# One layer of a hybrid decoder on eight cores: tables and constants later in the load stream, another order of gate/up work, residuals from the split inputs, convolution on ScalarE and VectorE

**Profiler page.** How to read it: one execution, slowest core, us unless ns; L and a number is a source line. 1 busy time by engine, 2 the same in 40 slices (tenths; PEclk the granted TensorE clock), 3 DMA queues, 4 the chain that set the end, 5 groups by cost and what they waited for, 6 DMA issues and landing times.

```text
span 341.9 us, 5496 instructions; the slowest of 8 cores (333.5 to 341.9 us)
## 1 busy us (share of the span) xinstructions
PE 318.9 (93%) x2193; PEld 295.4 (86%) x2193; DVE 258.4 (76%) x343; ACT 214.1 (63%) x315; POOL 48.2 (14%) x53
## 2 busy tenths in 40 slices
PE   6988599999999999999998999997999999999990
PEld 5877599999999999999997998567988888888870
DVE  2453667776668766996779998779899987888834
ACT  4351655566655565954566968585898767777720
POOL 0000000000002000041135596840100000000000
PEclk9699699999999999999999999998999999999996
DMA  7999999997619995799620696688499999996001
GB/s 189 212 288 300 340 334 343 337 323 247 213 67 323 326 323 177 281 365 334 227 117 1 220 357 287 246 225 308 146 319 324 339 341 345 335 357 251 17 0 33
DMA packets 16353, 86.48 MB, mean 253 GB/s; under 512 B 2612, under 2 KB 5116, under 8 KB 6532
## 3 DMA queue, kind: packets, MB, share of 16 engines
q1 hardware_dynamic: 16328, 86.14, 74.8%
HBM read 84.98 MB, written 1.15 MB: 252 GB/s over the span
## 4 chain that ended last, share of the span: by engine, by line
PE 69%; DVE 12%; POOL 5%; SPq 5%; DMA 5%; issue 2%; ACT 1%; POOLq 0%; DVEq 0%; ACTq 0%
PE banks L500 28%; PE banks L502 12%; PE banks L507 9%; PE banks L508 9%; PE banks L506 9%; DVE w_lo L1055 6%; DMA w_raw<-in_weights 5%; POOL taps L1459 4%; SPq L426 3%; SPq L450 1%; DVE x_hl L1174 1%; DVE x_res L1182 1%; ACT w_hi L822 1%; SPq L445 1%; DVE row_stats L1315 1%
## 5 line engine op out<-in xcount | busy, mean ns | idle before, releaser
L1055 DVE TENSOR_TENSOR w_lo<-w_raw,w_hi 128x1024 fp32r<-128x1024 f32 x152 | 179.4, 1228 | 42.1 <-ACT w_hi L822 42.1
L822 ACT ACTIVATE w_hi<-w_raw 128x1024 fp32r<-128x1024 f32 x152 | 151.4, 1050 | 27.2 <-PE banks L508 10.5
L500 PE MATMUL banks<-x_hl,w_hi 128*128 128x392 f32 x368 | 114.0, 379 | 10.6 <-DVE w_lo L1055 5.3
L502 PE MATMUL banks<-x_hl,w_lo 128*128 128x196 f32 x368 | 95.1, 258 | 0.0
L500 PEld LDWEIGHTS banks<-x_hl,w_hi 128*128 128x128 f32 x368 | 72.0, 196 | 13.5 <-issue 5.9
L502 PEld LDWEIGHTS banks<-x_hl,w_lo 128*128 128x128 f32 x368 | 73.2, 199 | 0.0
L500 PE MATMUL banks<-h_hl,w_hi 128*128 128x392 f32 x176 | 51.4, 364 | 0.0
L506 PE MATMUL banks<-w_hi,x_hi 128*68 128x256 f32 x176 | 50.1, 285 | 0.0
L507 PE MATMUL banks<-w_lo,x_hi 128*68 128x256 f32 x176 | 50.0, 284 | 0.0
L508 PE MATMUL banks<-w_hi,x_lo 128*68 128x256 f32 x176 | 50.0, 284 | 0.0
L502 PE MATMUL banks<-h_hl,w_lo 128*128 128x196 f32 x176 | 44.4, 252 | 0.0
(11 more groups left out here) (184 smaller groups left out, 349.6 us busy)
## 6 DMA issues: line engine op xcount, KB each, us to landing
w_raw<-in_weights SPq DMA_DIRECT2D x76, 1024.0 KB, 10.3
w_raw<-in_weights SPq DMA_DIRECT2D x8, 256.0 KB, 8.9
w_raw<-in_weights SPq DMA_DIRECT2D x2, 512.0 KB, 11.0
x_res<-in_x_t SPq DMA_DIRECT2D x4, 196.0 KB, 5.4
norm_rows<-in_last_norm SPq DMA_DIRECT2D x1, 544.0 KB
bias_dram<-bias_row SPq DMA_DIRECT2D x1, 512.0 KB
bias<-bias_dram SPq DMA_DIRECT2D x4, 96.0 KB
out_y<-z_rows SPq DMA_DIRECT2D x2, 136.0 KB
```

Source lines behind the costliest of these rows:

```text
L500: nc.tensor.matmul(out[:, 0:2 * w], part(w_hi, n, at), both, start=start, stop=False)
L502: return nc.tensor.matmul(out[:, 0:w], part(w_lo, n, at), hi, start=False, stop=stop)
L822: nc.scalar.activation(w_hi[:, n % SLOTS, at], raw(n)[:, at], ACT.Copy).then_inc(hi_ready, 1)
L1055: nc.vector.tensor_tensor(w_lo[:, n % SLOTS, at], raw(n)[:, at], w_hi[:, n % SLOTS, at].bitcast(F32), ALU.subtract).then_inc(lo_dve, 1)
```

**Timings so far.**

| what | before |
|---|---|
| time, median of 3 runs | 343.94 us |
| time of the profiled execution | 343.96 us |
| its span on the slowest core, core 7 | 341.9 us |
| spans of the eight cores | 333.5 to 341.9 us |
| busy on core 7: TensorE, VectorE, ScalarE, GpSimd | 318.9, 258.4, 214.1, 48.2 us |
| DMA | 86.48 MB, mean 253 GB/s |

**Task.**

```python
def swiglu(x, wg, wu, wd):
    return (jax.nn.silu(x @ wg) * (x @ wu)) @ wd

def short_conv(u, prev, w):
    T = u.shape[1]
    full = jnp.concatenate([prev.astype(u.dtype), u], axis=1)
    out = sum(w[j] * full[:, j:j + T] for j in range(CONV_WIDTH))
    return out, full[:, -(CONV_WIDTH - 1):]

def token_mixer(x, attend, conv_prev, w_in_l, conv_w_l, w_out_l):
    q, k, v, bg, cg, h = project(x, w_in_l)
    a, k_state, v_state = attend(q, k, v)
    c, conv_state = short_conv(cg * h, conv_prev, conv_w_l)
    y = jnp.concatenate([a, bg * c], axis=-1) @ w_out_l
    return y, k_state, v_state, conv_state

def trunk_layer(x, attend, conv_prev, w_in_l, conv_w_l, w_out_l, wg_l, wu_l, wd_l, g_l, b_l):
    x = layer_norm(DN_ALPHA * x + 0.5 * swiglu(x, wg_l[0], wu_l[0], wd_l[0]), g_l[0], b_l[0])
    y, ks, vs, cs = token_mixer(x, attend, conv_prev, w_in_l, conv_w_l, w_out_l)
    x = layer_norm(DN_ALPHA * x + y, g_l[1], b_l[1])
    x = layer_norm(DN_ALPHA * x + 0.5 * swiglu(x, wg_l[1], wu_l[1], wd_l[1]), g_l[2], b_l[2])
    return x, ks, vs, cs
```

**Patch.** Units 1 and 2 come in two pieces and in one instead of three each. The three small table loads are issued after unit 9 instead of ahead of unit 3, and the matmul that uses them stands after the up unit of group 4 instead of group 0. The six loads of constants are issued after unit 12 instead of after unit 3. In the gate/up part ScalarE and VectorE treat the result of a unit first and then split the unit four ahead, with the halves of the split set between the steps of the result. The residual matmuls read the split inputs (`x_hl`, `x2_hi`, `x2_lo`) instead of copies that were multiplied by alpha, and the added terms are multiplied by 1/alpha instead; the norms use epsilon/alpha**2. The convolution moves from GpSimd to one ScalarE and two VectorE operations per tile, and GpSimd's scaled copies of the residual are gone. The `epsilon` tile and the names of unused buffers are left out of the diff below, as are those places where only the factor 1/alpha is added.

```diff
 FIRST_PIECES = (((0, KT // 2), (KT // 2, KT), (KT, KT + KT // 2), (KT + KT // 2, TILES)),
-                *2 * (((0, KT // 2), (KT // 2, KT), (KT, TILES)),))
-
-FIRST_QUARTERS = ((0, 0), (0, 1), (1, 0), (2, 0))
+                ((0, KT), (KT, TILES)))
+
+FIRST_QUARTERS = ((0, 0), (0, 1))
+
+TABLE_GROUP = 4
 
 
...
             load_piece(0, 2)
             load_piece(0, 3)
-            for i in range(3):
+            for i in range(2):
                 load_piece(1, i)
-            for i in range(3):
-                load_piece(2, i)
+            for n in range(2, RAW + 1):
+                load(n)
             for dst, src in ((hot, one_hot), (bias_row, mask_row), (rel_tab, rel_bias)):
                 sp.dma_start(dst[:, :], src).then_inc(table_in, 16)
-            load(3)
+            for n in range(RAW + 1, RAW + 4):
+                load(n)
             for dst, src in ((coef[:, :], coef_in), (ident[:, :], identity), (key_ok[:, :], key_mask),
                              (kc_all[:, 0:WINDOW], cache_kt), (vc[:, :], cache_v),
                              (u_sb[:, :, OWN_P + 2:OWN_P + 4], state_t)):
                 sp.dma_start(dst, src).then_inc(consts_in, 16)
-            for n in range(4, U_D):
+            for n in range(RAW + 4, U_D):
                 load(n)
 
...
             for j in range(GROUPS):
                 gate_up("g", j)
-                if j == 1:
+                if j == TABLE_GROUP + 1:
                     pe.wait_ge(row_done, 1)
                 gate_up("u", j)
-                if j == 0:
+                if j == TABLE_GROUP:
 
                     pe.wait_ge(table_in, 48)
+                    pe.wait_ge(h_done, TABLE_GROUP)
                     nc.tensor.matmul(bank[0:N_HEADS, 7, 0:T_W], rel_tab[:, :], hot[:, :], start=True, stop=True
                                      ).then_inc(table_done, 1)
             for m in range(GROUPS):
             def residual_rows(L):
...
             def residual_rows(L):
 
                 pe.wait_ge(ident_done, 1)
-                pe.wait_ge(res_lo_done, L + 1)
                 for c in range(KT):
                     out = bank[0:OWN, Y_BANKS[L][c // 4], (c % 4) * P:(c % 4 + 1) * P]
-                    nc.tensor.matmul(out, res_hi[:, c, :], ident_r[:, :], start=False, stop=False)
-                    nc.tensor.matmul(out, res_lo[:, c, :], ident_r[:, :], start=False, stop=False)
+                    nc.tensor.matmul(out, x2_hi[:, c, :] if L else x_hl[:, c, 0, OWN_COLS], ident_r[:, :], start=False, stop=False)
+                    nc.tensor.matmul(out, x2_lo[:, c, :] if L else x_hl[:, c, 1, OWN_COLS], ident_r[:, :], start=False, stop=False)
 
...
             piece_hi(0, 3, hi_ready)
-            piece_hi(1, 0, first_hi)
+            piece_hi(1, 0, hi_ready)
             piece_hi(1, 1, hi_ready)
-            piece_hi(1, 2, hi_ready)
-            piece_hi(2, 0, first_hi)
-            piece_hi(2, 1, hi_ready)
-            piece_hi(2, 2, hi_ready)
-            for m in range(U_WI):
+            weight_hi(2)
+            weight_hi(3)
+            for m in range(U_D):
                 kind, j = UNITS[m]
-                weight_hi(m + AHEAD)
                 if kind == "g":
                     gate_part(j)
-                if kind == "u":
+                else:
                     up_part(j)
+                act.wait_ge(*landed(m + SLOTS))
+                act.wait_ge(units_done, m + 1)
+                weight_hi_half(m + SLOTS, 0)
+                if kind == "g":
+                    gate_silu(j)
+                else:
+                    hidden_hi(j)
+                weight_hi_half(m + SLOTS, 1)
+            for m in range(U_D, U_WI):
                 for c in range(KT):
                     if ends_in(c) == m:
                         if c < KT - 1:
 
                             nc.scalar.activation(warm[:, 0:1], eps[:, 0:1], ACT.Sqrt)
                             shifted_squares()
+                if m < U_WI - 1:
+                    weight_hi(m + SLOTS)
 
 
             act.wait_ge(r_done, KT)
             nc.scalar.activation(delta_sq[:, :], bank[:, DELTA, 0:T1], ACT.Square, scale=MEAN_SCALE).then_inc(delta_sq_done, 1)
             nc.scalar.activation(delta[:, :], bank[:, DELTA, 0:T1], ACT.Copy, scale=MEAN_SCALE).then_inc(delta_done, 1)
...
+            def first_taps(e):
+
+                act.wait_ge(u_done, e + 1)
+                for c in (2 * e, 2 * e + 1):
+                    nc.scalar.activation(conv[:, c, :], u_sb[:, c, 0:U_COLS - 2], ACT.Copy, scale=coef[:, C0 + c:C0 + c + 1]
+                                         ).then_inc(taps_first, 1)
+
+            first_taps(0)
             gate_out(0)
             act.wait_ge(pt_done, 1)
...
-            def residual_high(L):
-                act.wait_ge(own_done, L + 1)
-                nc.scalar.activation(res_hi[:, :, :], x_own[:, :, :], ACT.Copy).then_inc(res_hi_done, 1)
-
             def gated_part(e):
                 act.wait_ge(gated, e + 1)
                 cs = slice(2 * e, 2 * e + 2)
-                nc.scalar.activation(mix_hi[:, CT + 2 * e:CT + 2 * e + 2, :], gate_f32[:, cs, :], ACT.Copy).then_inc(gated_hi, 1)
+                nc.scalar.activation(mix_hi[:, CT + 2 * e:CT + 2 * e + 2, :], gate_f32[:, cs, :], ACT.Copy, scale=1 / ALPHA).then_inc(gated_hi, 1)
 
             gate_out(1)
+            first_taps(1)
             gated_part(0)
             for g in range(N_KV):
...
             weight_hi(U_BG + 1 + AHEAD)
             weight_hi(U_WO + AHEAD)
-            residual_high(0)
+            gated_part(1)
             nc.scalar.activation(warm[:, 0:1], eps[:, 0:1], ACT.Sqrt)
-            gated_part(1)
...
-            piece_lo(2, 2, lo_dve)
-            for m in range(U_WI):
+            weight_lo(2)
+            weight_lo(3)
+            for m in range(U_D):
                 kind, j = UNITS[m]
-                if m == 0:
+                if kind == "g":
+                    gate_parts(j)
+                else:
+                    up_parts(j)
+                weight_lo_half(m + SLOTS, 0)
+                if kind == "u":
+                    hidden_lo(j)
+                if m == 2 * TABLE_GROUP + 1:
                     dve.wait_ge(table_done, 1)
                     nc.vector.tensor_tensor(bias_row[:, :], bias_row[:, :], bank[0:N_HEADS, 7, 0:T_W], ALU.add).then_inc(row_done, 1)
-                if m < U_WI - 1:
-                    weight_lo(m + AHEAD)
-                if kind == "g":
-                    gate_parts(j)
-                if kind == "u":
-                    up_parts(j)
+                weight_lo_half(m + SLOTS, 1)
+            for m in range(U_D, U_WI):
                 for c in range(KT):
                     if ends_in(c) == m:
                         down_parts(c)
                         if c == KT - 2:
                             shift_residual()
+                if m < U_WI - 2:
+                    weight_lo(m + SLOTS)
 
 
 
             nc.vector.tensor_copy(p_t[0:OWN_P, 1, :], bank[0:OWN_P, PT_OWN, :]).then_inc(pt_dve, 1)
             weight_lo(U_BG + AHEAD)
 
...
+            def convolve(e):
+
+                n = U_COLS - 2
+                for j in (1, 2):
+                    for c in (2 * e, 2 * e + 1):
+                        w = C0 + CT * j + c
+                        dve.wait_ge(taps_first, c + 1) if j == 1 else dve.wait_ge(taps_added, c + 1)
+                        nc.vector.scalar_tensor_tensor(conv[:, c, :], u_sb[:, c, j:j + n], coef[:, w:w + 1], conv[:, c, :],
+                                                       ALU.mult, ALU.add).then_inc(taps_added if j == 1 else conv_done, 1)
+
             def gate(e):
 
                 dve.wait_ge(bgt_done, e + 1)
                                         ).then_inc(gated, 1)
                 dve.wait_ge(gated_hi, e + 1)
                 at = slice(CT + 2 * e, CT + 2 * e + 2)
-                nc.vector.tensor_tensor(mix_lo[:, at, :], gate_f32[:, cs, :], mix_hi[:, at, :].bitcast(F32), ALU.subtract
-                                        ).then_inc(gated_lo, 1)
-
-            def residual_low(L):
-                dve.wait_ge(res_hi_done, L + 1)
-                nc.vector.tensor_tensor(res_lo[:, :, :], x_own[:, :, :], res_hi[:, :, :].bitcast(F32), ALU.subtract
-                                        ).then_inc(res_lo_done, 1)
-
+                nc.vector.scalar_tensor_tensor(mix_lo[:, at, :], gate_f32[:, cs, :], 1 / ALPHA, mix_hi[:, at, :].bitcast(F32),
+                                               ALU.mult, ALU.subtract).then_inc(gated_lo, 1)
+
+            convolve(0)
             gate(0)
             for g in range(N_KV):
                 dve.wait_ge(att_hi, g + 1)
                 at = group_rows(g)
-                nc.vector.tensor_tensor(mix_lo[at, 0:GQA, 0:OWN_P],
-                                        bank[at, OUT_BANK[g], 0:GQA * OWN_P].rearrange("p (h q) -> p h q", h=GQA),
-                                        mix_hi[at, 0:GQA, 0:OWN_P].bitcast(F32), ALU.subtract).then_inc(att_lo, 1)
```

(113 more changed lines are left out.)

8 lines of the change are left out of this document (removed).

**Outcome.** The edit saved 1.4% of the run time.

| | before | changed |
|---|---|---|
| time, median of 6 runs each on one chip | 343.85 us | 339.56 us |
| ratio, 95% interval | | 0.9857 (0.9826 to 0.9888) |
| time of the profiled execution | 343.96 us | 338.90 us |
| its span on the slowest core | 341.9 us (core 7) | 336.9 us (core 0) |
| spans of the eight cores | 333.5 to 341.9 us | 333.5 to 336.9 us |

The change makes the kernel 1.2% faster by the medians, 4.3 us, and 1.4% by the ratio. The forecast was 335.3 us, 8.6 us faster.

The account below looks back on a forecast made before the run. TensorE was taken to bound the kernel, busy 318.9 of 341.9 us, with only its waits to win. Terms 5.3 + 2.8 + 1.5 + 0.5 - 1.5 = 8.6 us gave about 335.3 us, range 332.0 to 339.5.

Parts of the forecast that it names:

- The main cause: Weight stream: small loads ahead of unit 4 cost about 7.7 us of stream; issued after unit 12, TensorE's 5.3 us wait goes.
- The term: Moving the constants behind unit 12: 5.3 us of TensorE wait for unit 4 plus 2.8 us lost to the clock, 8.1 us.
- The clock: Slice of the unit 4 wait: granted clock 0.6, full in the slices beside it; about 2.8 us more lost to it.
- the row norm: TensorE's 2.0 us wait for normalised rows: with the convolution off GpSimd the weight halves start earlier, gaining 1.5 us.
- The first pieces: Start of the stream: unit 1 in larger pieces and unit 2 whole make TensorE wait longer, costing 1.5 us.
- The first wait of the output projection: TensorE's first wait in the output projection: the change was to give another 0.5 us there.

Follow-up runs that it names:

- both repairs: Changed kernel with units 1 and 2 in three pieces each again and the square-root table load back ahead of the second gate part: 336.92 us, ratio 0.9826.

**Why the prediction was right in its direction and twice too large.**

**The main cause holds: six small loads stood in the weight stream.** The prediction said that the constants ahead of unit 4 held the stream up for about 7.7 us and TensorE for 5.3 us, and that the clock behind that wait cost 2.8 us more. In the kernel before, ScalarE starts on unit 3 at 24.38 us and on unit 4 at 35.35 us on core 7; in the changed kernel at 22.23 and 25.98 us on core 0. With nothing but the six loads moved behind unit 12, the kernel before took 337.37 us instead of 344.01 us; with nothing but them moved back, the changed kernel took 342.89 us instead of 339.66 us, level with the kernel before (ratio 0.9986). That is the cause of the measured gain.

**The term was too large for the kernel's time: 8.1 us forecast.** Measured for the move alone were 6.6 us by the medians and 5.2 us by the ratio (2.8 to 7.6 us), and where it was undone in the changed kernel 3.2 and 2.7 us. For the one core from which it was read the term is about right: between 20 and 60 us core 7 gets through 274 instead of 219 matmuls with the constants moved alone, an estimated 7.9 us of work by the 138 to 140 that it does per 20 us from 60 to 100 us. But first, core 7 loses part of that again further on: it waits 0.9 us for low parts between 107 and 113 us, and its first feed-forward ends 6.4 us earlier (170.2 against 176.6 us). Second, the time is that of the slowest core, and the other cores had less to gain: the mean core ended the first feed-forward 4.0 us earlier (168.3 against 172.3 us). The prediction took one core's gain for that of the kernel. That the changed kernel loses less by the loads put back may be because TensorE there waits longer for the first units and so needs unit 4 later; that was not tried by itself.

The hold-up of the stream differs by core, too: with the constants back in the changed kernel, unit 4 follows unit 3 by 4.2 to 9.9 us, and without them by 2.8 to 3.9 us, so 1 to 7 us of stream, core by core.

The Trainium skill's page "DMA: Bandwidth & Descriptors" says under Bandwidth that transfers below 64 KB are governed by their descriptors. Of the six loads, 325 KB in all, two are below that (32.5 and 4 KB), three have 64 KB and one 96 KB. The trace shows that they cost more than their bytes, for in 6 us the stream otherwise moves some 1.6 MB (1 MB in 3.75 us), and that the last of them, 4 KB, landed 13.1 us after its issue in the kernel before. No run here tells which of the six holds the stream or whether descriptors are the reason.

**The clock followed the wait.** In the kernel before, core 7 has a granted clock of 0.86 in the 10 us from 40 us on, right behind the wait, part of it at 1.2 instead of 2.4 GHz, and gets through 61 matmuls there. With the constants moved alone the same core has 1.00 through its first 60 us and does 71 in the same 10 us.

**The step that failed is the row norm.** The prediction said that, with the convolution off GpSimd, ScalarE and VectorE would reach the last weight halves earlier and that the wait for the normalised rows would fall by 1.5 us. It rose, from 2.0 to 2.9 us on every core. The diff also swaps two lines of ScalarE: the table load of the square root now comes after the second gate part and ahead of the weight halves. Before, its 1.28 us lay in idle time; now they lie on the path gate part, table load, weight halves, row statistics. With the two lines swapped back alone the wait fell to 1.4 us and the kernel took 337.61 us. So the step had the wrong sign because I did not price the moved load. The load cost more than the wait: behind the 2.9 us the granted clock was below full on six of eight cores in the 8 us that follow, behind the 1.4 us on none, and all that follows the first feed-forward took 163.7 instead of 166.1 us in the mean of the cores. What is left after the swap, 2.0 to 1.4 us, fits the convolution's move and the dropped split of the residual, which took VectorE 0.76 us there; neither was tried by itself.

The Trainium skill's page "ScalarE: Activation LUTs", section What ACT_TABLE_LOAD costs, gives about 1283 ns for the load and 1380 ns more for a drain. The trace agrees on the load, 1.28 us. No drain shows around it here: it starts 0.01 us after the gate part ends, the next instruction starts 0.02 us after it, and moving the load took 1.5 us off the wait, not 2.7.

**The first pieces cost what was forecast.** The prediction allowed 1.5 us for unit 1 in larger pieces and unit 2 whole. With the three pieces each put back, the first feed-forward ended about 1.2 us earlier in the mean of the cores (168.01 against 169.26 us), and with the table load moved back too it ended at 168.1 us, against 169.1 us in the same set.

**The first wait of the output projection** fell by the forecast 0.5 us: from the closing matmul of the first norm to the output projection TensorE needs 42.5 us before and 42.0 us after in the mean of the cores (42.08 us on core 7 before, 41.49 us on core 4 after), and a pause of 0.7 us there, for which the profile shows no releaser, is gone.

**Sum.** Forecast: 8.1 + 1.5 + 0.5 - 1.5 = 8.6 us. By the parts as measured: 6.6 for the constants by the medians, -0.9 for the rows' wait, +0.6 for the output projection, -1.2 for the pieces, 5.1 us; with the 5.2 us of the ratio for the constants it is 3.7 us. The whole was 4.3 us in its own comparison, between the two, so the parts account for it within what the constants' term is known to. Late table rows may be in the rest: with the first pieces as before one core waited 1.6 us for the table row behind a late unit 13, and with both repairs one waited 2.9 us. In the two traces of the changed kernel itself no such wait shows, and how often it comes was not measured. The interleaved order of the halves was not tried by itself; from 40 to 80 us, a large part of the gate and up units, TensorE was busy throughout on every core in both kernels.

The measured 339.56 us lies at the upper end of the range given, 332.0 to 339.5 us, just past its bound.

**What to carry to other kernels.**

Small loads on the queue of a weight stream are paid in stream time, and the place that hurts is where the ring has not yet run ahead; moved from ahead of unit 4 to behind unit 12 they gave back 5.2 to 6.6 us. Where the slowest of eight cores is the metric, a gain read on that core is an upper bound, for then another core sets the time. When engines work in order, read every line that a diff moves for what now stands between an input and the engine that waits last: a table load of 1.28 us was free in idle time and cost 1.5 us of wait, and 2.4 us with the slower clock behind it, one line further down. Where a step that another engine waits for is put behind a wait for a future load, the stall arrives ahead of the load's own turn.

**What the runs showed that was not expected.**

- The slowest core sets the time, and the cores differ most in the first 40 us. In the kernel before the cores reach the end of the first feed-forward between 167.6 and 177.0 us, with the same instructions, and all that follows takes 164.5 to 166.7 us; cores 4 and 6 never waited for unit 4. Between the two traces the slowest core gained 6.5 us up to there and those two lost about 1 and 3 us (167.6 to 168.6 and 170.5 us). A second trace of the changed kernel has 172.1 us on its slowest core.
- Six loads with 325 KB held a stream that otherwise moves 1 MB in 3.75 us for 6 to 7 us on the worst cores and for about 1 us on the best.
- The longer TensorE waited for the normalised rows, the more cores had a slower clock behind it. Counted are cores whose granted clock was below full in the 8 us that follow the wait: behind 2.9 us 25 of 32 (the changed kernel twice, with the constants put back, with the three pieces put back), behind 2.0 us 6 of 16 (the kernel before, and with the constants moved alone; one core waited only 0.4 us there), behind 1.4 us 2 of 16 (the table load put back alone, and both repairs).
- The same hold-up came back at unit 13, behind the moved constants: with both repairs in the changed kernel ScalarE sat idle on one core for 4.53 us until it landed and started on it at 63.80 us; that core's span was 336.4 us and the others' at most 332.6 us.
